# Prompt and sample steps of a streaming encoder: the last down projection between the sample's projections, the last final norm mid-sample, and cache rows and weight copies at other places

**Profiler page.** The page is one execution under the profiler, slowest core; times in us unless marked ns, Lnnn a source line. Parts: engine busy times, 40 slices in busy tenths (PEclk is TensorE's granted clock), DMA queues, the critical chain, the costliest instruction groups (busy, mean ns, idle before and its releaser), DMA issues.

```text
span 3064.7 us, 52856 instructions; the slowest of 8 cores (3035.9 to 3064.7 us)
## 1 busy us (share of the span) xinstructions
PE 2722.8 (89%) x17306; PEld 1393.8 (45%) x17564; DVE 1494.7 (49%) x2904; ACT 1252.8 (41%) x2246; POOL 475.8 (16%) x875
## 2 busy tenths in 40 slices
PE   6677799999999999999799989999999999996766
PEld 3233344454444444454345444444445454444654
DVE  2252545465454734464546555564547345452334
ACT  3232344333553356433333344335523464322832
POOL 1012101210012110210021101210031002211510
PEclk9869999999999999999999999999999999997978
DMA  8978868745125441545245523552254313678966
GB/s 216 222 124 196 186 210 155 221 168 199 55 101 191 169 155 50 177 161 199 76 156 181 197 69 119 195 184 95 79 199 166 136 63 127 186 194 240 158 168 221
DMA packets 103748, 487.41 MB, mean 159 GB/s; under 512 B 11756, under 2 KB 32028, under 8 KB 62236
## 3 DMA queue, kind: packets, MB, share of 16 engines
q1 hardware_dynamic: 53728, 355.69, 33.8%
q0 software_dynamic: 33760, 91.01, 17.0%
q10 hardware_dynamic: 15996, 37.32, 3.2%
HBM read 481.82 MB, written 81.35 MB: 184 GB/s over the span
## 4 chain that ended last, share of the span: by engine, by line
PE 71%; DMA 10%; DVE 8%; issue 5%; ACT 4%; POOL 1%; DVEq 0%; ACTq 0%; POOLq 0%; SPq 0%
PE ps L466 21%; PE ps L1514 18%; PE ps L474 7%; PE ps L864 7%; PE ps L949 4%; PE ps L928 3%; PE ps L866 2%; DMA s_ring<-wslots 2%; DMA s_wk<-xp 2%; PE ps L1572 2%; PE ps L868 2%; DMA s_kbT<-cbk 1%; DVE s_wk L1064 1%; DMA pm_v<-s_stg 1%; ACT s_pT L997 1%
## 5 line engine op out<-in xcount | busy, mean ns | idle before, releaser
L1514 PE MATMUL ps<-s_Q,s_ring 128*128 128x512 bf16 (+2 forms) x3496 | 650.4, 346 | 56.5 <-DVE s_Q L424 28.5
L466 PE MATMUL ps<-s_hT,s_ring 128*128 128x512 bf16 (+1 forms) x2735 | 572.7, 367 | 51.5 <-DMA s_ring<-wslots 18.6
L1514 PEld LDWEIGHTS ps<-s_Q,s_ring 128*128 128x128 bf16 x3552 | 339.3, 101 | 350.1 <-issue 63.7
L466 PEld LDWEIGHTS ps<-s_hT,s_ring 128*128 128x128 bf16 x2784 | 266.3, 101 | 344.5 <-issue 65.8
L1004 ACT ACTIVATE s_pT<-ps,s_biasB 128x1024 bf16<-128x1024 f32 (+1 forms) x320 | 278.9, 904 | 162.9 <-PE ps L928 162.1
L1456 DVE TENSOR_TENSOR s_wk<-ps,s_wk 128x512 f32<-128x512 f32 (+1 forms) x216 | 139.1, 647 | 346.2 <-PE ps L466 316.6
L864 PE MATMUL ps<-s_ring,s_U 128*128 128x512 bf16 x1068 | 266.2, 389 | 35.4 <-DVE s_xt L883 17.8
L1443 ACT ACTIVATE s_wk<-ps,s_bg 128x512 f32<-128x512 f32 (+1 forms) x216 | 139.0, 651 | 338.8 <-PE ps L466 336.8
L997 ACT ACTIVATE s_pT<-ps 128x1024 bf16<-128x1024 f32 (+3 forms) x256 | 180.8, 742 | 187.5 <-PE ps L928 167.9
L1599 ACT ACTIVATE s_abuf<-ps 128x512 f32<-128x512 f32 (+1 forms) x198 | 110.8, 560 | 330.1 <-PE ps L1514 329.7
L949 PE MATMUL ps<-s_vb,s_pT 128*128 128x129 bf16 x2176 | 190.2, 225 | 11.4 <-DVE s_wk L1064 5.8
(11 more groups left out here) (179 smaller groups left out, 3250.5 us busy)
## 6 DMA issues: line engine op xcount, KB each, us to landing
s_ring<-wscr SPq DMA_DIRECT2D x192, 1024.0 KB, 5.4
s_ring<-wscr SPq DMA_DIRECT2D x64, 1152.0 KB, 5.7
s_wk<-xp SPq DMA_DIRECT2D x56, 512.0 KB, 5.9
s_ring<-wslots POOLq DMA_DIRECT2D x26, 1024.0 KB, 13.4
wscr<-s_ring SPq DMA_DIRECT2D x18, 1024.0 KB, 8.8
s_xt<-xp POOLq DMA_DIRECT2D x32, 512.0 KB, 5.2
y_p<-s_xt ACTq DMA_DIRECT2D x32, 512.0 KB, 4.2
s_ring<-wscr SPq DMA_DIRECT2D x16, 768.0 KB, 4.2
```

The source lines that it names most:

```text
L466: m = pe.e.matmul(bk[:, 0:ncols], lhsT=wv[0:kpart, k, c0:c0 + 128], rhs=rhs(k), start=(k == 0), stop=(k == K - 1))
L1514: m = pe.e.matmul(bank(key)[:, c0:c1], lhsT=wv[:, k, (cc % 2) * 128:(cc % 2 + 1) * 128], rhs=hF[:, k, c0:c1], start=(k == 0), stop=(k == K ...
```

**Timings so far.**

- time, median of 3 runs: 3069.9 us (3068.53 to 3073.81)
- profiled execution: 3065.77 us, span of its slowest core (core 2) 3064.7 us
- spans of the eight cores: 3035.9 to 3064.7 us
- mean granted clock, core 2: 0.959
- TensorE matmul busy: 2722.8 us, 89% of the span
- VectorE, ScalarE, GpSimd busy: 49%, 41%, 16%
- chain that ended last: PE 71%, DMA 10%, DVE 8%, issue 5%, ACT 4%, POOL 1%

**Computes.**

```python
D_MODEL, BATCH, SEQ, DEPTH = 1024, 16, 2048, 1
DEC_BATCH, DEC_SEQ, PAST_LEN, CHUNK, N_MEM = 16, 64, 4096, 64, 256
H_A, DH_A, H_B, DH_B, H_M, DH_M, D_FF, CONV_W = 8, 64, 4, 64, 4, 128, 2816, 3

def _band_attn_prompt(q, k, v, rel_bias):
    B, S = q.shape[:2]
    nc = S // CHUNK
    nk = (BAND_CHUNKS + 1) * CHUNK
    pad = ((0, 0), (WIN_A, 0), (0, 0), (0, 0))
    kp = jnp.pad(k, pad).reshape(B, nc + BAND_CHUNKS, CHUNK, H_A, DH_A)
    vp = jnp.pad(v, pad).reshape(B, nc + BAND_CHUNKS, CHUNK, H_A, DH_A)
    kband = jnp.concatenate([kp[:, j:j + nc] for j in range(BAND_CHUNKS + 1)], axis=2)
    vband = jnp.concatenate([vp[:, j:j + nc] for j in range(BAND_CHUNKS + 1)], axis=2)
    qc = q.reshape(B, nc, CHUNK, H_A, DH_A)
    qi = jnp.arange(CHUNK)
    kj = jnp.arange(nk)
    bias = _rel_bias(rel_bias, qi[:, None] + WIN_A - kj[None, :])
    key_pos = (jnp.arange(nc)[:, None] - BAND_CHUNKS) * CHUNK + kj[None, :]
    valid = key_pos >= 0
    s = jnp.einsum('bnqhd,bnkhd->bnhqk', qc, kband).astype(jnp.float32) * (DH_A ** -0.5) + bias[None, None]
    s = jnp.where(valid[None, :, None, None, :], s, NEG_INF)
    p = jax.nn.softmax(s, axis=-1).astype(v.dtype)
    o = jnp.einsum('bnhqk,bnkhd->bnqhd', p, vband)
    return o.reshape(B, S, D_A)

def _diff_attend(q, k, v, pos_q, pos_k, lam, slopes):
    s = jnp.einsum('bqhmd,bkhmd->bhmqk', q, k).astype(jnp.float32) * (DH_B ** -0.5)
    dist = jnp.abs(pos_q[:, None] - pos_k[None, :]).astype(jnp.float32)
    allowed = (pos_k[None, :] // CHUNK) <= (pos_q[:, None] // CHUNK)
    s = jnp.where(allowed, s - slopes[:, None, None, None] * dist, NEG_INF)
    p = jax.nn.softmax(s, axis=-1)
    a = (p[:, :, 0] - lam * p[:, :, 1]).astype(v.dtype)
    return jnp.einsum('bhqk,bkhe->bqhe', a, v)

def _mem_attend(q, mk, mv):
    B, T = q.shape[:2]
    s = jnp.einsum('bqhd,bmhd->bhqm', q, mk).astype(jnp.float32) * (DH_M ** -0.5)
    p = jax.nn.softmax(s, axis=-1).astype(mv.dtype)
    return jnp.einsum('bhqm,bmhd->bqhd', p, mv).reshape(B, T, D_M)

def _merge(oa, ob, om, gates, w_oa, w_ob, w_om, w_out):
    m = gates[:, :, 0] * (oa @ w_oa) + gates[:, :, 1] * (ob @ w_ob) + gates[:, :, 2] * (om @ w_om)
    return m @ w_out

def _conv_ffn(h, prev, w_up, w_conv, b_conv, w_down):
    T = h.shape[1]
    a, g = jnp.split(h @ w_up, 2, axis=-1)
    ext = jnp.concatenate([prev.astype(a.dtype), a], axis=1)
    c = b_conv
    for j in range(CONV_W):
        c = c + ext[:, j:j + T] * w_conv[j]
    y = (jax.nn.gelu(c) * g) @ w_down
    return y, ext[:, -(CONV_W - 1):]

# in reference(), the sample group; the prompt group before it has the same form
        h = _rmsnorm(xs, g_mix[l])
        qa, ka, va, qb, kb, vb, qm, gates = _in_proj(h, w_in[l], b_gate[l])
        oa, new_ak, new_av = _band_attn_sample(qa, ka, va, cache_a_k[l], cache_a_v[l], rel_bias[l])
        kk = jnp.concatenate([cache_b_k[l].reshape(Bd, L, H_B, 2, DH_B), kb], axis=1)
        vv = jnp.concatenate([cache_b_v[l], vb], axis=1)
        ob = _diff_attend(qb, kk, vv, L + jnp.arange(T), jnp.arange(L + T), lam, slopes)
        ob = _diff_out(ob, g_sub[l], lam_init)
        om = _mem_attend(qm, cache_mem_k[l], cache_mem_v[l])
        xs = xs + _merge(oa, ob, om, gates, w_oa[l], w_ob[l], w_om[l], w_out[l])
        f, conv_buf = _conv_ffn(_rmsnorm(xs, g_ffn[l]), state_ffn_conv[l],
                                w_up[l], w_conv[l], b_conv[l], w_down[l])
        xs = xs + f
        sa_k.append(new_ak)
        sa_v.append(new_av)
        sb_k.append(kb.reshape(Bd, T, H_B, 2 * DH_B))
        sb_v.append(vb)
        sconv.append(conv_buf)

    y_prompt = _rmsnorm(xp, g_final)
    y_sample = _rmsnorm(xs, g_final)
    return (y_prompt, y_sample,
            jnp.stack(pa_k), jnp.stack(pa_v), jnp.stack(pb_k), jnp.stack(pb_v),
            jnp.stack(pm_k), jnp.stack(pm_v), jnp.stack(pconv),
            jnp.stack(sa_k), jnp.stack(sa_v), jnp.stack(sb_k), jnp.stack(sb_v), jnp.stack(sconv))
```

**Change tried.**

- In step 8 the projection's parts and the six parts of step 7's down projection alternate: down part 0, kb, the convolution state of step 7, down part 1, vb, and so on; the last projection (qa) stands alone. Each down part of 6 or 8 matmuls deep is closed in a bank of its own and added to the residual rows by VectorE, 24 additions of 128x512 in place of 8.
- The final norm of step 7 and its stores of y run in the sample's attention, from tile 36 of 80, three tiles apart. GpSimd's load of the sample's residual rows comes after that attention.
- The copy of 448 kept rows of the A caches (`sa_k`, `sa_v`, from HBM to HBM) is issued in the step whose deferred down projection is step 2's, that is in the attention of step 3, in place of the sample's projection.
- Of the 34 weight slots of a step, 18 are copied from HBM to HBM in place of 8: three in the attention of step 0, five in that of step 1, ten in that of step 2. Those ten are also loaded from f32, with the cast, in step 1. 16 slots are written back from the ring in step 0, in place of 26.

```diff
--- before.py
+++ after.py
@@ -202,12 +202,14 @@
         if n < SAMPLE:
             norms += [("mix", n + 1, i) for i in range(len(tiles(n + 1)))]
         norms += [("fin", n, i) for i in range(len(tiles(n)))]
-        loads += [(n, ("in", g)) for _, g in PROJ]
+        for x, (_, g) in enumerate(PROJ):
+            loads += downs(n - 1)[x:x + 1] if n == 8 else []
+            loads += [(n, ("in", g))]
         if defers(n - 1):
             loads += downs(n - 1)
         loads += [(n, ("mg", f)) for f in range(8)]
         loads += [(n, ("out", g)) for g in range(2)] + [(n, ("up", c)) for c in range(NFF // 2)]
-        if not defers(n):
+        if n == 8:
             loads += downs(n)
     norm_no = {key: u for u, key in enumerate(norms)}
     load_no = {key: w for w, key in enumerate(loads)}
@@ -226,8 +228,11 @@
         return ring[:, load_no[(n, key)] % NRING, c0:c0 + K * ncol].rearrange("p (k c) -> p k c", k=K)
 
 
-    kept_late = [key for key in SLOT_KEYS if key in [("mg", 4), ("mg", 6), ("out", 0)] or key[0] == "up" and key[1] % 2]
-    keep_load = {key: load_no[(("mem", 0) if key[0] == "mem" else 0, key)] for key in SLOT_KEYS}
+    kept_in = {0: [("out", 0), ("up", 2), ("up", 6)], 1: [("mg", 1), ("mg", 4), ("mg", 7), ("up", 1), ("up", 5)],
+               2: [("mg", f) for f in (0, 2, 3, 5, 6)] + [("out", 1)] + [("up", c) for c in (0, 3, 4, 7)]}
+    kept_late = sum(kept_in.values(), [])
+    last_f32 = {key: step - 1 for step, keys in kept_in.items() for key in keys}
+    keep_load = {key: load_no.get((("mem", 0) if key[0] == "mem" else last_f32.get(key, 0), key), -1) for key in SLOT_KEYS}
     kept_loads = {w: key for key, w in keep_load.items() if key[0] != "mem" and key not in kept_late}
     from_f32 = lambda w: w <= keep_load[loads[w][1]]
 
@@ -622,7 +627,11 @@
 
     def t_proj(n):
         t_wait_hT("mix", n)
-        for kind, g, fm, tm in proj_parts(n):
+        for x, (kind, g, fm, tm) in enumerate(proj_parts(n)):
+            if n == 8 and x == 1:
+                t_cs(7)
+            if n == 8 and x < 6:
+                t_down_part(7, x // 3, x % 3)
             t_slot(n, ("in", g))
             wv = wview(n, ("in", g), 0, KD, 512)
             if fm:
@@ -639,7 +648,9 @@
                 t_cs(3)
 
     def a_proj(n):
-        for kind, g, fm, tm in proj_parts(n):
+        for x, (kind, g, fm, tm) in enumerate(proj_parts(n)):
+            if n == 8 and x == 1:
+                a_cs(7)
             if n == 0 and kind == "ka":
                 a_setup_late()
             if fm:
@@ -669,7 +680,9 @@
                         a_stats("mix", n + 1, i, tiles(n + 1)[i][1])
 
     def d_proj(n):
-        for kind, g, fm, tm in proj_parts(n):
+        for x, (kind, g, fm, tm) in enumerate(proj_parts(n)):
+            if n == 8 and x < 6:
+                d_down_part(7, x // 3, x % 3)
             if n == 0 and kind == "qa":
                 d_setup_late()
             if fm:
@@ -695,6 +708,7 @@
     def p_proj(n):
         if not prompt(n):
             pool.wait_ge("pv", 7, len(items(7)) - 1)
+            pool.wait_ge("hist", 7, NFF - 1)
             for s in range(4):
                 m = pool.e.memset(va[0:64, s, :, :].rearrange("p h d -> p (h d)")[:, 0:520].rearrange("p (h d) -> p h d", d=130)[:, :, 128:129], 1.0)
             pool.wait_ge("full", ("ug", 7, NFF - 1))
@@ -1109,10 +1123,10 @@
 
     def p_attn(n):
         its = items(n)
-        late_keys = {(0, 0): 0, (0, 8): 1, (0, 20): 2, (1, 0): 3, (1, 12): 4, (1, 24): 5, (1, 36): 6, (1, 48): 7}
+        late_keys = {x * {0: 4, 1: 12, 2: 8}[n]: key for x, key in enumerate(kept_in.get(n, []))}
         for i, (kind, h, kt, j, q0, q1, u, first, last) in enumerate(its):
-            if (n, i) in late_keys:
-                p_keep_late(kept_late[late_keys[n, i]])
+            if i in late_keys:
+                p_keep_late(late_keys[i])
             for what, to, _ in filled(n, i):
                 p_late(n, what, to)
                 if n == 1 and (what == "dn" and to[2] == 3 or (what, to) in (("ka", 3), ("tva", 3), ("qa", 3))):
@@ -1127,6 +1141,10 @@
                     pool.wait_ge("ssq_b", n, u - 1)
                 pool.wait_ge("diff", n, u)
                 pool.e.tensor_tensor(out=wk[:, 5, :], in0=d, in1=d, op=ALU.mult).then_inc(*v.up("p_sq", ("sq_b", n, u)))
+        if n == 1:
+            for _, (cg, part, i), _ in tail(n):
+                if i == 3:
+                    p_cast(*loads[load_no[(0, ("dn", cg, part))] + NRING])
 
 
 
@@ -1138,7 +1156,7 @@
     cached = [x for x in STILES if not new_keys(*x)]
     cache_no = {x: q for q, x in enumerate(cached)}
     S_END = {su: max(i for i, x in enumerate(STILES) if x[0] == su) for su in range(6)}
-    NHELD = 16
+    NHELD, FIN_AT = 16, 36
     khome = kbT[:, :, :].rearrange("p a c -> p (a c)").rearrange("p (t c) -> p t c", c=512)
     vhome = vb[:, :, :, :].rearrange("p t h d -> p (t h d)")[:, 0:8192].rearrange("p (t c) -> p t c", c=512)
     sbank = lambda i: ps[i % 2]
@@ -1300,6 +1318,11 @@
         for i in range(len(STILES) + 4):
             if i < len(STILES):
                 a_s_exp(i)
+            for k in range(4):
+                if i == FIN_AT + 3 * k:
+                    a_stats("fin", 7, k, 128)
+                if i == FIN_AT + 3 * k + 5:
+                    a_store_y(7, k)
             for su in behind(i, {"B": 3}):
                 a_s_rms(su)
 
@@ -1388,6 +1411,9 @@
             d_s_kT(i + 2)
             if i < len(STILES):
                 d_s_mask(i)
+            for k in range(4):
+                if i == FIN_AT + 3 * k + 2:
+                    d_fin_rows(7, k)
             for su in behind(i, {"A": 1, "B": 1, "M": 1}):
                 d_s_norm(su)
             for su in behind(i, {"B": 4}):
@@ -1476,6 +1502,8 @@
         c = ntok(n)
         for f in range(8):
             g = [wk[:, (f % 2) * 3 + bb, 0:c] for bb in range(3)]
+            if n < 2:
+                p_cast(*loads[load_no[(n, ("mg", f))] + NRING])
             if defers(n - 1) and f >= 4:
                 p_load_x(n, f - 4)
             pool.wait_ge("gmul", n, f, 1)
@@ -1483,9 +1511,7 @@
             pool.wait_ge("gmul", n, f, 2)
             pool.wait_ge("m01", n, f)
             pool.e.tensor_tensor(out=U[:, f, 0:c], in0=g[0], in1=g[2], op=ALU.add).then_inc(*v.up("p_m", ("m", n, f)))
-            if n == 0:
-                p_cast(*loads[load_no[(n, ("mg", f))] + NRING])
-        if n == 0:
+        if n < 2:
             for x in range(2):
                 p_cast(n, ("up", x + 1))
 
@@ -1557,6 +1583,27 @@
             for j in range(2):
                 m = pe.e.transpose(out=bk[0:NFF, j * 128:(j + 1) * 128], in_=ahist[:, hb, :, j], identity=identf[:, :])
             m.then_inc(*v.up("pe_gemm", ("full", key)))
+
+    def t_down_part(n, cg, part):
+        key, (k0, k1) = (n, ("dn", cg, part)), DN_K[part]
+        t_slot(*key)
+        wv = wview(*key, 0, k1 - k0, 512)
+        pe.wait_ge("ffn", n, NFF - 1)
+        for i in range(4):
+            bk = begin(("dnp", n, cg, part, i))
+            for k in range(k0, k1):
+                m = pe.e.matmul(bk, lhsT=U[:, k, i * 128:(i + 1) * 128], rhs=wv[:, k - k0, :], start=(k == k0), stop=(k == k1 - 1))
+            m.then_inc(*v.up("pe_gemm", ("full", ("dnp", n, cg, part, i))))
+        t_slot_done(*key)
+
+    def d_down_part(n, cg, part):
+        for i in range(4):
+            gk = ("dnp", n, cg, part, i)
+            r = xt[:, i, cg * 512:(cg + 1) * 512]
+            dve.wait_ge("full", gk)
+            dve.wait_ge(*(("accp", n, cg, part - 1, i) if part else ("res1", n, i, cg)))
+            dve.e.tensor_tensor(out=r, in0=bank(gk), in1=r, op=ALU.add
+                                ).then_inc(*v.up("d_late", ("accp", n, cg, part, i), freed(gk), *([("res2", n, i, cg)] if part == 2 else [])))
 
     def t_down(n):
         for cg in range(2):
@@ -1851,10 +1898,10 @@
                 p_attn(n)
             else:
                 p_sample()
+            if n == 8:
+                p_fin(7)
             p_merge(n)
             p_ffn(n)
-            if not defers(n):
-                p_fin(n)
 
     def sync_program():
         s_setup()
@@ -1874,7 +1921,7 @@
                         s_early(n + 1, i)
                     if key == ("up", ((0, 4, 6, 8) if n else (6, 7, 8, 10))[i]):
                         s_ahead(n + 1, i)
-            if (n, key) == (8, ("in", 5)):
+            if (n, key) == (2, ("dn", 0, 1)):
                 for i in range(2):
                     sp.e.dma_start(out=sa_k[i, 0:448, :], in_=cak[i, 64:512, :]).then_inc(*v.up_dma("stored_c", ("stored_c",)))
                     sp.e.dma_start(out=sa_v[i, 0:448, :], in_=cav[i, 64:512, :]).then_inc(*v.up_dma("stored_c", ("stored_c",)))
```

**Outcome.** Change in run time: -0.77%.

The changed kernel takes 3047.7 us (median of 6 runs, 3039.4 to 3055.5), against 3069.9 us before; the ratio of the two is 0.9923, 95% interval 0.9900 to 0.9946, about 24 us less. The profiled execution took 3041.7 us, with core spans of 3007.4 to 3040.7 us.

What follows compares the result with a forecast made beforehand. TensorE carries 71% of the chain, but was taken to stand idle behind transfers where the change acts. Terms: 28 - 7 + 12 - 3 = 30 us gained, so 3040 us, expected between 3020 and 3056.

Steps and rivals of the forecast that it cites:

- 28 us gained: Step 7's down projection and the sample's projection: begun at 2732 us, they end near 2796 in place of 2827, less stalls.
- 7 lost in its attention: Sample's attention, bound by casting loads of the cache: 2 MB of y now fall into it, an estimated 7 us given back.
- 12 gained in step 0: Step 0's merge and feed-forward part, starved on DMA: ten fewer write-backs should return about 12 us.
- 3 lost in step 1: Step 1, where TensorE is full: ten casting loads more cost perhaps 3 us.
- Down parts fill that wait.: Behind step 7's down projection: down parts fill the 26.01 us stage-buffer wait for the store of sb_k.
- the store of 26.01 us: After step 7's final norm: a stage buffer waits 26.01 us for the store of sb_k.
- priced the move of the copy at nothing: Cache rows' copy: moves to an attention with idle DMA engines, at no cost.
- almost nothing: From the down projection's end near 2771 to 2812 us: TensorE does almost nothing, granted clock falling to 0.64.
- The end at 2796 us in place of 2827: Down and sample's projections, 38.5 and 24 us of matmuls: begun at 2732 us, they end near 2796 in place of 2827.
- the stalls that the prediction names: Alternating down and sample's projections: a few microseconds of stalls for weights.
- the norm costs nothing: Sample's attention: the final norm's ScalarE and VectorE work hides in the cache-load wait, 20.81 us before the change.
- ten fewer write-backs: Step 0's merge and feed-forward part: ten fewer write-backs, one of which alone held the chain 14.10 us, return about 12 us.

**Why the prediction was right, and where its steps were off.**

The prediction said 3040 us (3020 to 3056), made of 28 us gained at the sample's projection, 7 lost in its attention, 12 gained in step 0 and 3 lost in step 1. Measured were 3047.7 us, a ratio of 0.9923 to the kernel before, some 24 us less. Direction and range held; one step named the wrong cause, three terms were too small, and that the sum came near is in part luck.

**The main cause.** The copy of the kept cache rows (3.6 MB from HBM to HBM) had run against the final norm's stores and the sample's projection. Moved alone to the attention of step 3, it shortened the stretch from step 7's last gate to the sample's first key tile from 89.1 to 75.0 us (medians of eight cores), and the kernel to a ratio of 0.9947 (0.9927 to 0.9967): 16 us by the ratio (10 to 22), of 24 for the whole change. By the stretches it is 11.5, as the sample's attention became 2.6 us longer. The four y stores then landed in 6.1 us in place of 25.7, and the 128 KB store of sb_k, for which VectorE had waited 26.9 us, in 4.2. TensorE, idle in that time, had waited 12.0 us for a weight load on the copy's own queue and then 5.2 us for VectorE. Put back into the changed kernel the copy cost 11 us (cores 4 to 7); there a weight load, not a store, took the delay, 18.51 us on one core.

**"Down parts fill that wait."** This was the wrong step. With all down parts run ahead of the projection the stretch took 70.0 us, against 65.1 us with alternation: of the 24.0 us gained ahead of the sample's attention, alternation is worth 4.9, the copy 14.1, and the norm and the y stores out of the way, with the sums closed in parts, the other 5.0 (75.0 to 70.0). These shares hold for this order of steps; with the copy back in its old place the rest of the change still gained some 13 us there (89.1 to about 76), and alternation alone against the old wait was not run. The prediction had the store of 26.01 us on its list "amid the stores of y and the cache copies", but took the wait as given and looked for work to put into it, and it priced the move of the copy at nothing, as it spoke only of the place where the copy went to. That place was judged rightly: with the copy moved alone, step 3 took 352.1 us, as before. One reading of it was too strong as well: from 2771 to 2812 us TensorE was not doing "almost nothing" but was busy for 15.6 of 41 us.

The Trainium skill, page "DMA: Bandwidth & Descriptors", section "Queues, rings and completion order", says that each DMA engine serves the queues it has work for in turn, a packet at a time. The runs agree in kind: beside the copies on SyncE's queue the store of sb_k on ScalarE's queue took 26.9 us in place of 4.2; what share of it is the engines and what the memory is not told apart here.

**28 us gained, 24.0 measured.** The forecast was read on core 2, and there the stretch did become 28.0 us shorter; but in the kernel before, this core's stretch had been 4 us longer than the median of the eight, and the median shrank by 24.0. The hit on core 2 is in part an accident of two errors. The end at 2796 us in place of 2827 would be 31 us, not 28, which left 3 us for the stalls that the prediction names. The PE work, foreseen at 64 us from 2732 to 2796, took 62, from 2727 to 2789 us, without such stalls, but ahead of it stands a wait that was not foreseen. Each down part, the first too, waits for the last gate of the feed-forward part before its first matmul, though the first part reads only the first eight blocks; the down projection before took the blocks one after the other, each behind its own gate. In the timeline of the changed kernel TensorE waits for that gate:

```profile
2727.35 1.46 PE L1595 MATMUL ps<-s_ring,s_U 128*128 128x512 bf16 x6 [3.19 <-DVE s_U L1693]
```

In the kernel before, the first down matmul follows the last feed-forward matmul without a gap, at 2732.13 us. The wait is 3.2 us long by this row and on all eight cores; no run took it away.

**7 us lost in the sample's attention, 9.1 measured.** The mechanism was right, but it is less than half of the loss. The 7 us were put down to the y stores in the way of the cache loads, and these cost 4.2: with one-row stores the attention took 125.5 us in place of 129.7, and no core's chain held a wait for a cache load there, but the slowest core's held all four rows of the norm. Without the norm, with the stores kept, it took 130.3 us, and the slowest core's chain held two cache loads of 22.82 and 27.09 us. So two supplies pace this stage by turns, the casting loads of the cache and ScalarE, and the norm costs nothing as long as the stores are there, as the prediction said. Of the rest, 2.6 us came already with the copy's move alone; that this is because the attention then starts earlier in the cache stream is not shown. Another 2.0 us lie in the first eight key tiles (11.9 us in place of 9.9), where the exponentials now load their table first (1.28 us). That the last two overlap is possible; with both norm and stores taken away no kernel was run.

**12 us gained in step 0, 16.7 measured; 3 lost in step 1, 6.2 there and 2.2 in steps 2 and 3.** Both terms had the right sign and were too small, and their errors nearly cancel: 9 foreseen, 8.3 measured, which is luck. With the weight copies put back as before, step 0's merge and feed-forward part took 192.1 us in place of 179.2, step 1 322.0 in place of 328.7, and steps 2 and 3 686.0 in place of 688.3: 12.9 gained against 9.0 lost by the copies, from a single run. The other 3.8 us of step 0 are between that kernel and the kernel before; GpSimd issues its casting loads earlier in merge 0 in the one, which may be their cause and was not tested. The prediction put the gain down to ten fewer write-backs. The record holds a second candidate that it left out: three slots of step 0 are loaded in bf16 from their copies, so that from 200 to 400 us 15 casting loads stand in place of 18, beside three write-backs in place of ten. No run tells the two apart. Nor is it one shortage throughout: from 260 to 280 us the DMA share fell from 0.93 to 0.60 while TensorE's busy time rose from 10.53 to 16.42 us, but from 340 to 360 us the share rose from 0.67 to 0.88 while TensorE's rose from 11.70 to 15.22.

The part that was not priced is the seam between attention 1 and merge 1: the merge's first weights are now a casting load, issued while the DMA engines are full (share 1.01 from 532 to 554 us), and it holds the chain for 22.81 us; in 22 us there TensorE was idle for 4. Rows of busy time, changed kernel, core 2, at that seam:

```profile
532.00:554.00 22.00, 18.02 (x139) 8.74 (x142) 10.79 (x24) 11.30 (x23) 1.68 (x7) 1.00 1.01 211
```

**What to carry to other kernels.**

When a small store takes 26 us, ask what else the DMA engines carry at that moment before filling the wait with work: here the mover of 3.6 MB could go to an earlier attention with idle DMA engines, in one edited line, and that gave 16 us by the kernel's ratio (10 to 22) of 24. When a long accumulation is split into parts, let each wait for its own inputs only: with one wait for the last input at the start of all, TensorE stood idle for 3.2 us. Where two supplies pace a stage by turns, taking work from one of them can give nothing (the sample's attention took 130.3 us without the norm and 129.7 with it), and adding to the one that is short costs (4.2 us for 2 MB of stores). A time read on one core carries that core's own surplus: the stretch ahead of the sample's attention shrank by 28.0 us on core 2 and by 24.0 at the median of eight.

**What the runs showed of the hardware.**

- A copy of 3.6 MB from HBM to HBM on SyncE's queue lengthened stores on ScalarE's queue: 512 KB landed in 25.7 us beside it and in 6.1 us without it, and 128 KB issued behind these stores in 26.9 and 4.2 us.
- ScalarE loads its table for 1.28 us at the sample's first exponential, on the chain; before, the final norm had loaded it at 2768.73 us, while TensorE was still at the down projection. The Trainium skill, page "ScalarE: Activation LUTs", section "What ACT_TABLE_LOAD costs", gives 1283 ns for the load; the trace's 1.28 us agrees.
- The granted clock is 1.00 (2.4 GHz) from 2727 to 2790 us, all through the alternating stretch, where TensorE is busy for 61.6 of 63 us. In the kernel before it was 0.50 (1.2 GHz) from 2795 to 2815 us; TensorE had run no matmul from 2788.3 to 2800.3 us. Its 0.64 from 2780 to 2800 us is a mean over both levels. A row of the alternating stretch, changed kernel, core 2:

```profile
2740.00:2760.00 20.00, 19.84 (x114) 9.99 (x116) 7.95 (x13) 1.52 (x4) 1.21 (x2) 1.00 0.63 203
```
